# Head norms of the second block: sums in four column tiles, the inverse on 128 columns, and a spread through memory

## The edit

The ones matrix is cut to 32 columns and each sum becomes four matmuls of 128 columns, one in each column tile of 32 columns of the array: tokens 0 to 127 of the 512 columns land on partitions 0 to 31, the next 128 on partitions 32 to 63, and so on, in 128 columns of PSUM. The root and the reciprocal are then taken on 128 x 128 in place of 128 x 512. As the inverse of one column now lies on 32 partitions only, SyncE stores one row of each tile (4 x 128 values) to a row in memory and loads that row back with a broadcast to all 128 partitions; VectorE multiplies when it has landed. VectorE's reciprocal (`inverse`) and multiplication (`head_norm`) are now two steps with other work of VectorE between them, so the order of that engine changes throughout this stretch. SyncE places each store and load behind the refill that NORM_AFTER names, and its loop over refills is unrolled to hold them. Several semaphores are merged, and the memset of the tile that warms TensorE at the start goes from VectorE to GpSimd.

```diff
+NORM_AFTER = dict(K0="K2", K1="K3", K2="Z0", K3="Q0", Q0="Z1", Q1="Q2", Q2="Z2", Q3="V0", dq0="dq0", dq1="dq2", dq2="dk0",
+                  dk0="dk1", dk1="dk2", dk2="dv0", eq0="eq1", eq1="eq2", eq2="ek0", ek0="ek1", ek1="ek2", ek2="ev0",
+                  y0="ev1", y1="G1", y2="G3", y3="G4")
...
+        norm_rows = nc.dram_tensor("norm_rows", (len(SUMS), 4 * P), F32, kind="Internal").ap()
...
-        root2 = root[:, :, :].rearrange("p a b -> p (a b)")[:, 0:1024].rearrange("p (a b) -> p a b", a=2)
+        root2, quick2 = (root[:, :, :].rearrange("p a b -> p (a b)")[:, o:o + 256].rearrange("p (a b) -> p a b", a=2) for o in (0, 256))
...
-            T1 = (B2 + ORDER.index("V0")) // RING + 3
-            for i in range(RING, T1 * RING):
+            def rows_spread(name):
+
+                j = SUMS.index(name)
+                sp.wait_ge(inverse_ready, j + 1)
+                sp.dma_start(norm_rows[j].rearrange("(i c) -> i c", i=4), quick2[0:P:32, j % 2, :]).then_inc(rows_out, 16)
+                sp.wait_ge(rows_out, 16 * (j + 1))
+                if j >= 2:
+                    sp.wait_ge(mnorm, j - 1)
+                sp.dma_start(inv2[:, j % 2, :], norm_rows[j:j + 1].to_broadcast([P, 4 * P])).then_inc(rows_in, 16)
+
+            for i in range(RING, RB0):
                 refill(i, i % RING)
...
-            with sp.Fori(T1, RB0 // RING) as t:
-                for j in range(RING):
-                    refill(t * RING + j, j)
-            for i in range(RB0 // RING * RING, RB0):
-                refill(i, i % RING)
+                for name in SUMS:
+                    if i == B2 + PLACE[NORM_AFTER[name]] + RING:
+                        rows_spread(name)
...
-                mm(ps[:, sum_bank(j), :], ones, src, start=True, stop=True).then_inc(msum, 1)
+                for i in range(4):
+                    m = mm(ps[32 * i:32 * i + 32, sum_bank(j), 0:P], ones[:, 0:32], src[:, i * P:(i + 1) * P], start=True, stop=True,
+                           tile_position=(0, 32 * i))
+                m.then_inc(msum, 1)
...
-                f(root2[:, j % 2, :], ps[:, sum_bank(j), :], ACT.Sqrt, bias=e2, scale=1.0 if name in CONV else 1.0 / P)\
+                f(root2[:, j % 2, :], ps[:, sum_bank(j), 0:P], ACT.Sqrt, bias=e2, scale=1.0 if name in CONV else 1.0 / P)\
...
+            def inverse(name):
+
+                j = SUMS.index(name)
+                dve.wait_ge(mroot, j + 1)
+                v.reciprocal(quick2[:, j % 2, :], root2[:, j % 2, :]).then_inc(inverse_ready, 1)
+
             def head_norm(name, dst, gain):
                 j = SUMS.index(name)
-                dve.wait_ge(mroot, j + 1)
-                link(v.reciprocal(inv2[:, j % 2, :], root2[:, j % 2, :]))
+                dve.wait_ge(rows_in, 16 * (j + 1))
...
+            inverse("K0")
+            short_conv("K3")
             gdn_norm("K0")
-            short_conv("K3")
+            inverse("K1")
+            decays_third()
             gdn_norm("K1")
-            decays_third()
...
             low_of("dq2")
-            dil_norm("dq0")
+            inverse("dq0")
             next_state(0)
             low_of("dk0")
+            dil_norm("dq0")
...
             dil_weights(7)
+            inverse("y3")
+            low_of("UG0")
             y_norm(3)
-            low_of("UG0")
...
+            nc.gpsimd.memset(inv[:, 3, L - P // 2:L], 1.0).then_inc(const_ready, 1)
+            pool.wait_ge(const_ready, 1)
             pool.wait_ge(first_loaded, 32)
```

More of the change, by code:

```diff
@@ L338, in build @@
         zeroed = sem("zeroed")
-        keep_ready = sem("keep_ready")
-        masks_rounded = sem("masks_rounded")
+        const_ready = sem("const_ready")
         h_added = sem("h_added", 16)
@@ L412, in build @@
         gate_a = sem("gate_a")
-        gate_v1 = sem("gate_v1")
-        gdiag_ready = sem("gdiag_ready")
+        gates_step = sem("gates_step")
         gb_full = sem("gb_full")
@@ L431, in build @@
         vn_zeroed = sem("vn_zeroed")
-        gtot_ready = sem("gtot_ready")
         u_full = sem("u_full")
@@ L445, in build @@
         small_moved = sem("small_moved")
-        d_cols = sem("d_cols")
         ya_ready = sem("ya_ready")
@@ L476, in build @@
         acc_full = sem("acc_full")
+        inverse_ready = sem("inverse_ready")
+        rows_out = sem("rows_out")
+        rows_in = sem("rows_in")
         block = ctx.enter_context(nc.Block())
@@ L654, in keep_busy @@
                     mm(ps[:, bank, :].rearrange("p (a b) -> p a b", a=4), keep, keep4, start=True, stop=True)
-            pe.wait_ge(keep_ready, 1)
+            pe.wait_ge(const_ready, 1)
             keep_busy(6, 17)
@@ L716, in scores @@
                         W(pe, "q_zeroed", 2, l)
-                        pe.wait_ge(masks_rounded, 3)
+                        pe.wait_ge(const_ready, 4)
                     W(pe, "qk_ready", 3 * head + 3, l)
@@ L1094, in decay_rows @@
             def decay_rows():
-                pe.wait_ge(gdiag_ready, 1)
+                pe.wait_ge(gates_step, 2)
                 for o, src in enumerate((gt_[:, 5, :], gt_[:, 0, :])):
@@ L1825, in keys_scaled @@
                 act.wait_ge(x_out, 4)
-                act.wait_ge(gtot_ready, 1)
+                act.wait_ge(gates_step, 4)
                 act.wait_ge(qk_full, 4)
@@ L1936, in _ @@
             conv_act("K3")
-            act.wait_ge(gate_v1, 1)
+            act.wait_ge(gates_step, 1)
             f(gt_[0:GH, 2, :], gt_[0:GH, 1, :], ACT.Ln).then_inc(gate_a, 1)
@@ L1964, in _ @@
             f(MB[:, :, :, :], MB[:, :, :, :], ACT.Exp).then_inc(d_exp, 1)
-            act.wait_ge(d_cols, 1)
+            act.wait_ge(gates_step, 3)
             f(tiny[:, 64:80], tiny[:, 32:48], ACT.Exp).then_inc(gcols, 1)
@@ L2207, in link @@
                 dve.wait_ge(chain_v, Chain.base + Chain.n)
-            v.memset(inv[:, 3, L - P // 2:L], 1.0).then_inc(keep_ready, 1)
             v.memset(small[:, 59:60], EPS2).then_inc(zeroed, 1)
@@ L2605, in decays_second @@
                 dve.wait_ge(gate_a, 1)
-                v.tensor_scalar(R(1), g8[0:GH, 3, :], 1.0, None, ALU.add).then_inc(gate_v1, 1)
-                dve.wait_ge(gate_v1, 1)
+                v.tensor_scalar(R(1), g8[0:GH, 3, :], 1.0, None, ALU.add).then_inc(gates_step, 1)
+                dve.wait_ge(gates_step, 1)
                 link(v.tensor_copy(R(0), g8[0:GH, 0, :]))
@@ L2625, in decays_third @@
                                 ident[0:GH, 0:GH].rearrange("p (a b) -> p a b", b=1).to_broadcast([GH, GH, T]), ALU.mult)\
-                    .then_inc(gdiag_ready, 1)
+                    .then_inc(gates_step, 1)
             def last_decays():
@@ L2636, in last_decays @@
                                             tiny[r, 32 + GH * p:40 + GH * p], ALU.subtract)
-                m.then_inc(d_cols, 1)
+                m.then_inc(gates_step, 1)
             def lower_part():
@@ L2659, in _ @@
             decays_second()
+            inverse("K0")
+            short_conv("K3")
             gdn_norm("K0")
-            short_conv("K3")
+            inverse("K1")
+            decays_third()
             gdn_norm("K1")
-            decays_third()
+            inverse("K2")
+            short_conv("Q0")
             gdn_norm("K2")
-            short_conv("Q0")
-            gdn_norm("K3")
+            inverse("K3")
             short_conv("Q1")
             last_decays()
+            gdn_norm("K3")
+            inverse("Q0")
+            short_conv("Q2")
             gdn_norm("Q0")
-            short_conv("Q2")
+            inverse("Q1")
+            short_conv("Q3")
             gdn_norm("Q1")
-            short_conv("Q3")
             lower_part()
@@ L2677, in _ @@
                     .then_inc(small_out, 1)
+            inverse("Q2")
+            short_conv("V0")
             gdn_norm("Q2")
-            short_conv("V0")
-            gdn_norm("Q3")
+            inverse("Q3")
             dve.wait_ge(gcols, 2)
@@ L2683, in _ @@
             dve.wait_ge(d_exp, 3)
-            v.tensor_copy(tiny[:, 160:192].rearrange("p (c h) -> p h c", c=4), GB[:, :, 63:T:64]).then_inc(gtot_ready, 1)
+            v.tensor_copy(tiny[:, 160:192].rearrange("p (c h) -> p h c", c=4), GB[:, :, 63:T:64]).then_inc(gates_step, 1)
             def invert_blocks():
@@ L2700, in _ @@
             invert_blocks()
+            gdn_norm("Q3")
             short_conv("V1")
@@ L2752, in _ @@
             low_of("dq2")
-            dil_norm("dq0")
+            inverse("dq0")
             next_state(0)
             low_of("dk0")
+            dil_norm("dq0")
             value_rest(1)
             low_of("dk1")
-            dil_norm("dq1")
+            inverse("dq1")
             next_state(1)
             low_of("dk2")
-            dil_norm("dq2")
+            dil_norm("dq1")
+            inverse("dq2")
             value_rest(2)
             low_of("dv0")
-            dil_norm("dk0")
+            dil_norm("dq2")
+            inverse("dk0")
             next_state(2)
             low_of("dv1")
```

(40 more changed lines are left out.)

## The computation

```python
def _rms(t, g):
    t32 = t.astype(jnp.float32)
    return t32 * lax.rsqrt(jnp.mean(t32 * t32, axis=-1, keepdims=True) + EPS) * g.astype(jnp.float32)

def _l2norm(t):
    return t * lax.rsqrt(jnp.sum(t * t, axis=-1, keepdims=True) + EPS)

# gated delta net, heads of 128, 8 heads, 256 tokens
q = _l2norm(heads(q, GDN_DK)) * (GDN_DK ** -0.5)
k = _l2norm(heads(k, GDN_DK))
...
o = _rms(o, norm_g) * silu(z)
# dilated attention, 12 heads of 128
q = _rms(q.reshape(B, S, DIL_HEADS, DIL_HD), q_norm_g)
k = _rms(k.reshape(B, S, DIL_HEADS, DIL_HD), k_norm_g)
```

## Baseline

| | |
|---|---|
| time, median of 3 runs | 1673.55 us (1673.4 to 1673.68) |
| profiled execution: its own time, its span | 1673.84 us, 1672.0 us |
| granted TensorE clock over the span | 0.999 of full speed |
| TensorE matmul (PE) busy | 1637.4 us, 98% |
| VectorE (DVE) busy | 994.8 us, 59% |
| ScalarE (ACT) busy | 669.5 us, 40% |
| chain that ended last | PE 87%, DVE 7%, ACT 4%, issue 1% |

### One profiled run, no edit

One profiled execution on the slowest core, in us unless ns is written; L12 is line 12 of the kernel. 1 busy time (PEld: TensorE's weight loads), 2 busy tenths in 40 slices (PEclk: granted clock), 3 DMA queues, 4 the chain that ended last, 5 costly groups with the idle time before them and its releaser, 6 DMA issues.

```text
span 1672.0 us, 27269 instructions
## 1 busy us (share of the span) xinstructions
PE 1637.4 (98%) x10821; PEld 1299.4 (78%) x10821; DVE 994.8 (59%) x1740; ACT 669.5 (40%) x1175; POOL 61.5 (4%) x52
## 2 busy tenths in 40 slices
PE   9989999999899999999999999999999999999998
PEld 7869999988699999878899989997454454545444
DVE  7987777669888776488667697766212212121222
ACT  2264444322654443566453577633222222322222
POOL 0100000001000000015100000000000000000000
PEclk9999999999999999999999999999999999999999
DMA  7314666743146667433312433437999999999996
GB/s 288 126 51 152 243 236 227 281 181 125 70 148 247 243 248 292 181 112 121 115 63 92 150 126 127 168 137 292 369 423 421 423 421 423 421 423 421 422 421 256
DMA packets 64157, 404.82 MB, mean 242 GB/s; under 512 B 12992, under 2 KB 14656, under 8 KB 15424
## 3 DMA queue, kind: packets, MB, share of 16 engines
q1 hardware_dynamic: 63488, 401.86, 62.0%
q10 hardware_dynamic: 576, 1.65, 0.3%
HBM read 402.04 MB, written 1.44 MB: 241 GB/s over the span
## 4 chain that ended last, share of the span: by engine, by line
PE 87%; DVE 7%; ACT 4%; issue 1%; DMA 0%; SPq 0%; DVEq 0%; ACTq 0%
PE ps L863 25%; PE ps L1476 21%; PE ps L1005 10%; PE ps L685 7%; PE ps L1451 4%; PE ps L1467 4%; DVE inv L2532 2%; PE ps L1343 1%; PE ps L1375 1%; DVE wlo L2711 1%; DVE big L2593 1%; PE ps L695 1%; PE ps L1415 1%; PE ps L1354 1%; ACT wb L1873 1%
## 5 line engine op out<-in xcount | busy, mean ns | idle before, releaser
L2330 DVE TENSOR_TENSOR wlo<-ring,whi 128x2048 fp32r<-128x2048 f32 x76 | 174.2, 2292 | 59.8 <-ACT whi L1665 59.2
L863 PE MATMUL ps<-hg_hi,wlo 128*128 128x272 f32 (+1 forms) x672 | 191.4, 285 | 0.0
L863 PE MATMUL ps<-hg_hi,whi 128*128 128x272 f32 (+1 forms) x672 | 191.0, 284 | 0.0
L863 PE MATMUL ps<-hn_lo,whi 128*128 128x272 f32 (+1 forms) x672 | 190.8, 284 | 0.0
L1476 PE MATMUL ps<-big 128*64 128x512 f32 x816 | 181.8, 594 | 0.8 <-ACT big L2154 0.8
L1476 PE MATMUL ps<-ring,big 128*64 128x512 f32 x816 | 181.7, 594 | 0.6 <-ACT big L2170 0.6
L1665 ACT ACTIVATE whi<-ring 128x2048 fp32r<-128x2048 f32 x76 | 145.0, 1908 | 74.8 <-PE ps L863 63.1
L1476 PEld LDWEIGHTS ps<-ring,big 128*64 128x64 f32 x816 | 57.3, 137 | 107.7 <-issue 107.3
L1476 PEld LDWEIGHTS ps<-big 128*64 128x64 f32 x816 | 57.5, 137 | 107.4 <-issue 106.6
L2999 DVE SCALAR_TENSOR_TENSOR big<-big,ps 128x256 f32<-128x256 f32 x34 | 16.3, 481 | 203.5 <-ACT big L2166 203.5
L685 PE MATMUL ps<-hn,ring 128*128 128x272 f32 x576 | 136.0, 393 | 0.0
(11 more groups left out here) (464 smaller groups left out, 3549.4 us busy)
## 6 DMA issues: line engine op xcount, KB each, us to landing
ring<-in_stream SPq DMA_DIRECT2D x277, 1024.0 KB, 5.2
big<-in_stream SPq DMA_DIRECT2D x102, 1024.0 KB, 12.1
h<-in_xT SPq DMA_DIRECT2D x1, 1088.0 KB, 5.2
out_xT<-h SPq DMA_DIRECT2D x4, 256.0 KB, 2.4
big<-in_consts ACTq DMA_DIRECT2D x1, 896.0 KB, 4.7
cst<-in_consts SPq DMA_DIRECT2D x1, 576.0 KB, 6.3
cs<-in_c_rows SPq DMA_DIRECT2D x1, 512.0 KB, 19.0
big<-in_consts ACTq DMA_DIRECT2D x1, 326.5 KB, 3.9
```

The lines of the kernel that those rows point to most:

```text
L863: m = mm(out, a[:, at_:at_ + P], b[:, kept], start=first and i == 0, stop=last and i == 2)
L2330: v.tensor_tensor(wlo[j][:, :], ring[:, j, :], whi[d % 3][:, :], ALU.subtract).then_inc(wlo_ready, 1)
```

## On the chip

Run time went up by 1.0%.

The changed kernel took 1691.08 us (median of four runs, 1690.46 to 1691.74) against 1673.62 us (median of four runs) for the kernel before: 1.0105 times as long, with a 95% interval of 1.0089 to 1.0121. The forecast was 1664 us, 10 us faster; it is 17.5 us slower.

What follows compares the result with a forecast made beforehand. The prediction took TensorE to bound the stretch, busy 373.77 of 385 us. It summed 10 (sums) + 4 (VectorE) - 2 (y3) - 2 (other late norms) = 10 us saved, giving 1664 us, range 1656.5 to 1672.

Steps and rivals of the forecast that it cites:

- 10 us on the sums: At the 24 norm sums, TensorE's own saving: 0.41 us each from overlapping column tiles, 10 us in all.
- 4 on VectorE: At the 24 reciprocals, about 2.5 us less each for VectorE; 4 us of it returns through TensorE's 11 us idle.
- 4 for the way through memory: Cost of the inverses' transfers: 2 us at y3 before the up-projections, 2 us for norms that come late elsewhere.
- TensorE bounds the stretch, so VectorE's saving counts only through idle time: In the changed stretch TensorE is busy 373.77 of 385 us; VectorE's saving can return only through 11 us idle.
- The sum costs 0.45 us in column tiles and saves 10 us in all: At each of 24 sums, four overlapping 128-column tiles take 0.45 us in place of 0.86, saving 10 us.
- Two transfers of about 2 us each: At each norm, the inverse's way through memory is two transfers in series of about 2 us each.
- Most are hidden behind VectorE's other work and the next projection: Most norms' transfers are covered by other work; the last is not, and 2 us is allowed for late norms elsewhere.
- The last norm, y3, costs 2 us: At the chain's end before the up-projections, 0.85 + 4 us replaces 3.3 us, costing about 2 us.
- The strongest way to the other side: Sums without tile overlap (0.9 us), one norm in four holding TensorE 2 us behind refills: about 1683 us; slower 0.12.

## Looking back

### Why the prediction was wrong

**The main cause.** The inverse's way through memory stands in VectorE's order, which is fixed: when the rows aren't there, VectorE stops, and the masks, weights and convolutions behind them wait too, and TensorE for those. With the store and the load left out and everything else of the change kept, the up-projections began 19.2 us sooner (1064.4 in place of 1083.6 us); the whole loss is 17.5 us. The lists of waits of TensorE, VectorE and ScalarE show no wait for a weight refill in this stretch of the changed kernel, so refills that SyncE sent later aren't the cause. The loss falls on 11 of the 24 norms. With that of Q3 alone put back (the last query norm of the gated delta net) the kernel took 1680.4 us, with the ten last put back, and VectorE's old order there, 1680.1 us, with both 1669.8 us.

From the first gates' sums to the up-projections the prediction won 10 us on the sums and 4 on VectorE, and gave back 4 for the way through memory. Measured there, the sums won 9.3 us, TensorE's idle time rose by 20.5 us, and 5.6 us went to a lower clock, for which the prediction had no term.

**TensorE bounds the stretch, so VectorE's saving counts only through idle time.** True as far as it goes, but read in one direction only. 11 us of idle time bound what can be won; they bound nothing that can be lost. VectorE was busy for 287 of 385 us in this stretch before, and the chain of waits went through it at several masks and norms, so a longer path there could reach TensorE. The 4 us that the prediction took as won there didn't come: TensorE's idle time rose from 11.2 to 31.7 us.

**The sum costs 0.45 us in column tiles and saves 10 us in all.** The mechanism held and the size was near: the tiles overlap, and 24 sums took 9.3 us off TensorE's busy time at full clock, 0.39 us a sum. A sum kept TensorE for 0.86 us before; eight instructions now start at 998.11 and the next matmul at 998.47 us, 0.36 us later, and so it is wherever no wait follows. These rows of the timeline of the changed kernel show it (start, duration):

```profile
998.11 0.43 PE L1034 MATMUL ps<-big,cst 128*32 128x128 f32 x8
998.47 0.94 PE L1088 MATMUL ps<-big 128*128 128x128 f32 x6
```

The Trainium skill (TensorE: Matmul & The Clock Gate, "Why this matters for your kernels") gives 2.38 times for three tiles of 32 columns with 512 moving columns; four tiles here gave 0.86 / 0.36 = 2.4 times with 128 moving columns each. The 0.50 us between the two isn't all won, as the neighbours pay some of it: the sum now starts 0.31 us behind the matmul ahead of it, before 0.22 us, and the two matmuls behind it start 0.21 us apart, before 0.11 us. That leaves 0.31 us at this sum, against the 0.39 us in the mean of all 24.

**Two transfers of about 2 us each.** This term was mis-sized. The store of 2 KB took 1.57 us, the broadcast load of 256 KB took 4.7 us (median of 24). The rows that stood for it were a store of 256 KB (2.0 us) and loads of 16 KB among one another (1.9 us), none a broadcast. Here a refill of 1 MB follows the load on SyncE and slows it: with the refill held until the load had landed, the load took 3.2 us and the kernel 6.8 us less. The Trainium skill (DMA: Bandwidth & Descriptors, "Anatomy of one DMA") puts the time of a transfer issued by GpSimd at about 2.0 us plus its bytes at 436 GB/s; for 256 KB that makes an estimate of 2.6 us, under the 3.0 us that the quickest of these loads, issued by SyncE, took.

**"Most are hidden behind VectorE's other work and the next projection."** This is the step that failed. Between a reciprocal and its multiplication the change places one low part of 2.3 us or one convolution of 2.7 us, with a mask or weights at times; the way takes 1.57 + 4.7 = 6.3 us. So 14 of 24 were not covered: VectorE stood still for 33.6 us in all, where the prediction allowed 2 us for the last norm and 2 us for all others. A wait of VectorE doesn't always reach TensorE. In the kernel with Q3 and the ten late norms put back, 13 norms go through memory, VectorE waits for six of them, 17.0 us in all, and the kernel is 4.2 us faster than before.

**The norm of Q3** was not looked at by itself, and it was the costliest. Its row left 5 us late, because SyncE was sending the blocks for VectorE's inversion of 16x16 blocks, and its multiplication stood behind that inversion, which in turn waited for transfers queued behind the row of Q2 (the query norm ahead of it) and a refill. TensorE stood for 9.5 us before the query products and then ran them at a lower clock. Moving Q3 to the front of SyncE's and VectorE's orders won only 2.5 us, since then the inversion and the convolution behind it came late. In both orders one waited for the other; the old reciprocal of 3.3 us on the engine fitted in there.

**The last norm, y3, costs 2 us.** Right in place, too small: TensorE waited 5.1 us for it (1.0 us before), and the clock fell within that wait.

**The strongest way to the other side** was given as column tiles that don't overlap, together with transfers that wait behind a refill and cost TensorE 12 us, 1683 us in all. The first half was false. The second was right in that the transfers hold TensorE, but the refill that slowed a load was the one behind it, and the loss was larger: 20.5 us of idle time, and the clock.

With no way through memory the stretch was 3.1 us shorter than before. There the sums won 9.2 us as well, but TensorE's idle time rose by 4.1 us, among it a wait of 2.2 us before the query products and 1.4 us more at the last norm, and 4.1 us of its work ran at half clock, 2.1 us lost. Open is how much of this falls to each of the places where VectorE's order changed.

### What to carry to other kernels

A step taken off an engine and sent through memory is paid by the engine that waits for it: count, for each one, what work stands in that engine's order between the send and the use, against the measured time of the transfer beside whatever is issued right after it. An idle sum of the bounding engine limits the gain of a change, not its loss. Where the wait doesn't reach the bounding engine (13 of these norms together) the same change wins; where it does, keep the longer instruction on the engine.

### What the runs showed of the hardware

A wait of TensorE can cost more than its length. Around the 9.5 us wait before the query products the granted clock was 0.70 in the mean of 797 to 814 us, a mixture of the two levels 1.2 and 2.4 GHz, and the 32 query products took 6.31 us where they took 3.57 us at full clock:

```profile
807.08 6.31 PE ps L1139 x32
```

So this one wait of 9.5 us cost 12.2 us. It isn't so behind every wait. In the changed kernel the clock stayed full behind a wait of 2.0 us that ended at 783.1 us; with Q3 and the ten late norms put back, the same wait of 2.0 us was followed by 3.4 us at half clock:

```profile
783.55:786.96 3.41, 3.41 (x6) 2.04 (x7) 3.07 (x6) 2.44 (x5) 1.59 (x2) 0.50 0.03 8
```

Why it fell in the one and not in the other is open.

A reciprocal on 128 x 128 took 0.95 us and one on 128 x 512 took 3.35 us: three quarters of the columns save 2.4 us.
